# A twelfth weight piece with a home outside the ring, and h kept in the order of chunks, in a two-layer trunk with mixture-of-experts

### What does this kernel compute?

```python
def trunk(x, ...):
    h = x
    for layer in range(2):
        if layer == 0:
            h = h + gla_mixer(rmsnorm(h, gla_norm), ...)
        else:
            k, v, c = shared_kv(h, kv_norm, kv_w, kv_b_f)      # rmsnorm(h) @ kv_w
            h = h + fox_mixer(rmsnorm(h, fox_norm), k, v, c, ...)
        h = h + hier_moe(rmsnorm(h, ffn_norm[layer]), ...)
    return rmsnorm(h, final_norm)

def hier_moe(x, ...):        # x: (256, 1024)
    g_idx = top1(softmax(x @ w_coarse + b_coarse))             # one of 4 groups
    j_idx = top2(softmax((x @ w_fine + b_fine)[group g_idx]))  # two of its 8 experts
    return sum over the two experts e of
        gate_e * ((silu(x @ w_gate[e]) * (x @ w_up[e])) @ w_down[e])
    # w_gate[e], w_up[e]: 1024 x 512;  w_down[e]: 512 x 1024
```

### Which lines change?

Piece 11 of each layer's first round is taken out of the ring too. Its two halves go into two corners: `xn`, and a new tensor `nook` in which small tensors of the mixers now lie (the decay's weights, the softmax's statistics and others). It is issued once ScalarE has squared the second half of h, `xn` being where the squares are thrown. The ring's fills move by one.

`xn` is therefore no copy of h for the gather. h itself is stored in the order of chunks (element q*8+c of a row at c*128+q), the gather reads it unnormalised, and the selection is multiplied by 1/rms of each token, with a product more in each round. The combined outputs are summed in `acc` (the same memory as `xn`) from the first round on, and in the last round acc is added to h. x is loaded into `xn`, and ScalarE copies it to h in the new order.

```diff
-ANNEX = (6, 7, 10)
+ANNEX = (6, 7, 10, 11)
...
 def laps(fill):
-    return fill // RING + 1 - (sum(n <= fill for n in NO_PIECE) if fill % RING == SUMS_HOME else 0)
+    return fill // RING + 1 - sum(n <= fill and n % RING == fill % RING for n in NO_PIECE)
...
-        h8 = h[:].rearrange("p t (q c) -> p t c q", c=DC)
-        xn = sb("xn", [P, TC, DC, P])
+        h8 = h[:].rearrange("p t (c q) -> p t c q", c=DC)
+        xn = sb("xn", [P, TC, D])
+        x8 = xn[:].rearrange("p t (q c) -> p t c q", c=DC)
...
+        nook = sb("nook", [P, 2048])
...
-        half_sums = ring[:, SUMS_HOME, :].rearrange("p (a c t) -> p a c t", a=8, c=4)
+        half_sums = [ring[:, n % RING, :].rearrange("p (a c t) -> p a c t", a=8, c=4) for n in NO_PIECE[0:2]]
...
+        corners = [s.rearrange("p (j n) -> p j n", j=JB) for s in (xflat, nook[:])]
...
-        y_out = xn[:].rearrange("p t a b -> p t (a b)")
+        acc, y_out = xn, h
...
+        def by_chunks(v):
+            return v.rearrange("p (q c) -> p c q", c=DC)
+
+        def h_half(t, half):
+            return h8[:, t, :, half * HALF // DC:(half + 1) * HALF // DC]
...
             def expert_piece(ph, rd, k, held=None):
 
+                if rd.first and k == PIECES - 1 and not ph.overflow:
+                    sp.wait_ge(sem("squared"), (TC, 2 * TC + 1)[ph.layer])
+                    four = part_of_four(ph.layer, rd.times(JB), k)
+                    for half, dst in enumerate(corners):
+                        sp.dma_start(dst, four[:, :, half * HALF:(half + 1) * HALF]).then_inc(sem("half_landed"), 16)
+                    return
...
                     if k not in ANNEX:
                         n = k - in_annex(k)
-                        if n < RING:
-                            await_used(ph.base + n - RING)
-                        else:
-                            await_left(ph, first, n - RING)
+                        await_used(ph.base + n - RING)
+                    elif k == PIECES - 1:
+                        pass
...
                     if k < RING:
-                        await_left(ph, first, (1, 2, 3, 4, 5, 8, 9, 11)[k])
+                        await_left(ph, first, (0, 1, 2, 3, 4, 5, 8, 9)[k])
...
             for t in range(TC):
-                small_load(h[:, t, :], x[0, t * P:(t + 1) * P, :], f"x_in{t}")
+                small_load(xn[:, t, :], x[0, t * P:(t + 1) * P, :], f"x_in{t}")
...
                     for t in range(TC):
-                        mm = pe.matmul(b, xn[:, t, c, :], sel[:, t, :], start=(t == 0), stop=(t == TC - 1))
+                        mm = pe.matmul(b, h8[:, t, c, :], sel[:, t, :], start=(t == 0), stop=(t == TC - 1))
...
+                    in_corners = rd.first and not ph.overflow
                     for f in range(FC):
+                        if in_corners and f == FC - 1:
+                            ws.append((None, sem("half_landed"), 48 * ph.layer + 32))
+                            continue
...
-                                w = ws[f][0][:, j, n] if rd.split_down else ws[j][:, f, n]
+                                if in_corners and f == FC - 1:
+                                    w = corners[half][:, j, :]
+                                else:
+                                    w = ws[f][0][:, j, n] if rd.split_down else ws[j][:, f, n]
...
-                    pe.wait_ge(ph.sel_ready, ph.number(rd, 1))
+                    pe.wait_ge(ph.sel_ready, at_round(r, 2, 2))
...
                             for t in range(TC):
+                                pe.wait_ge(sem("h_whole"), t + 1)
                                 turn_h_before(t)
...
             spread_first("ak")
+            for t in range(TC):
+                ins = a.copy(h8[:, t, :, :], x8[:, t, :, :])
+            step(ins)
...
-            def scale(tag, t):
-                inverse(tag, t)
-                v.tensor_scalar(xn[:, t, :, :], h8[:, t, :, :], stat[:, 2, t:t + 1], None,
-                                ALU.mult).then_inc(sem("xn_ready"), 1)
...
-                    hs = h[:, t, u * HALF:(u + 1) * HALF]
-                    freed(v.tensor_tensor(hs, hs, bank(f"{tag}_y{t}{u}"), ALU.add), f"{tag}_y{t}{u}")
+                    hs = h_half(t, u)
+                    freed(v.tensor_tensor(hs, hs, by_chunks(bank(f"{tag}_y{t}{u}")), ALU.add), f"{tag}_y{t}{u}")
...
-                scale(f"m{l}", 0)
+                inverse(f"m{l}", 0)
...
-                scale(f"m{l}", 1)
+                inverse(f"m{l}", 1)
...
                     for t in range(TC):
-                        ins = v.tensor_tensor(sel4[:, t], s_bc,
+                        ins = v.tensor_tensor(wsel4[:, t], s_bc,
                                               place[:, t, cols].unsqueeze(2).to_broadcast([P, JB, SLOTS]),
                                               ALU.is_equal)
                     ins.then_inc(ph.sel_ready, 1)
-                    if rd.first and not ph.overflow:
+                    dve.wait_ge(ph.sel_ready, at_round(r, 2, 1))
+                    for t in range(TC):
+                        ins = v.tensor_scalar(sel[:, t, :], wsel[:, t, :], stat[:, 2, t:t + 1], None, ALU.mult)
+                    ins.then_inc(ph.sel_ready, 1)
+                    if early:
...
+                    if rd.last:
+                        dve.wait_ge(ph.h_added, at_round(r, QUARTERS, 0))
+                        for t in range(TC):
+                            if ph.layer == 0:
+                                ins = v.tensor_tensor(h8[:, t, :, :], h8[:, t, :, :], by_chunks(acc[:, t, :]), ALU.add)
+                            else:
+                                ins = v.tensor_tensor(by_chunks(acc[:, t, :]), h8[:, t, :, :], by_chunks(acc[:, t, :]),
+                                                      ALU.add)
+                            ins.then_inc(sem("h_whole"), 1)
...
-                        v.tensor_tensor(hs, hs, PS[:, b, :], ALU.add).then_inc(ph.h_added, 1)
+                        if early:
+                            ins = v.tensor_copy(sums, PS[:, b, :])
+                        elif rd.last and ph.layer == 0:
+                            ins = v.tensor_tensor(h_half(t, half), h_half(t, half), by_chunks(PS[:, b, :]), ALU.add)
+                        else:
+                            ins = v.tensor_tensor(sums, sums, PS[:, b, :], ALU.add)
+                        ins.then_inc(ph.h_added, 1)
```

More of the change, by code:

```diff
@@ L66 @@
 NO_PIECE = (SUMS_HOME, FOX_BASE, FOX_BASE + 8)
-assert all(n % RING == SUMS_HOME for n in NO_PIECE)
 GLA_ORDER = ["aq", "ak", "av0", "av1", "ar0", "ar1"]
@@ L200 @@
 NORMS = {"g": 0, "go": 2, "m0": 6, "f": 8, "m1": 10, "last": 12}
-XN = {"g": 1}
 TURNED = (0, 4, 5, 7)
@@ L259, in trunk @@
         upto = sb("upto", [P, 2 * P])
-        lower = sb("lower", [P, P])
         causal = sb("causal", [P, 3 * P])
@@ L266, in trunk @@
         gains = sb("gains", [P, 6, DC])
-        wa = sb("wa", [P, DC, SLOTS])
         wf = sb("wf", [P, DC, FH])
-        wa2 = sb("wa2", [P, QKW])
-        aT = sb("aT", [P, T])
         rstd_g = sb("rstd_g", [P, TC])
@@ L275, in trunk @@
         stat = sb("stat", [P, 3, 8])
-        out_gain = sb("out_gain", [DC, P])
+        nook = sb("nook", [P, 2048])
         ids = sb("ids", [1, EXTRA], I32)
@@ L302, in trunk @@
         sT = carve(9216, GH, 3 * P)
-        xflat = xn[:].rearrange("p a b c -> p (a b c)")
+        xflat = xn[:].rearrange("p t d -> p (t d)")
         lflat = la.rearrange("p a b -> p (a b)")
@@ L315, in trunk @@
             at += n
-        o_g = xn[:].rearrange("p t a b -> p t (a b)")
+        o_g = xn
         oT_g = [carve(8192, 4, T)[:, c, :] for c in range(4)] + [xT[:, c, :] for c in range(4, DC)]
@@ L323, in trunk @@
         foxT = carve(10240, DC, T)
-        half_sums = ring[:, SUMS_HOME, :].rearrange("p (a c t) -> p a c t", a=8, c=4)
+        half_sums = [ring[:, n % RING, :].rearrange("p (a c t) -> p a c t", a=8, c=4) for n in NO_PIECE[0:2]]
         p_f = carve(8192, PBUF, 3 * P)
         pT_f = carve(10240, PBUF, 3 * P)
[L330 to L338, removed]
+        gT_f = xflat.rearrange("p (m t) -> p m t", m=DC)
+        mx_f, nm_f, sum_f, inv_f = (nook[:, 32 * i:32 * (i + 1)].rearrange("p (a b) -> p a b", a=FH) for i in range(4))
+        z_f, soft_f, lf_n = (nook[:, 128 + 32 * i:128 + 32 * (i + 1)].rearrange("p (a b) -> p a b", a=TC)
+                             for i in range(3))
+        rstd_d = nook[:, 256:512].rearrange("p (a b) -> p a b", a=TC)
         rstd_bc = sb("rstd_bc", [P, T])
-        c_neg = sb("c_neg", [FH, T])
+        c_neg = nook[0:FH, 512:768]
+        lower, aT, wa2 = nook[:, 0:128], nook[:, 768:1024], nook[:, 1024:1536]
+        wa = nook[:, 1536:1792].rearrange("p (a b) -> p a b", a=DC)
+        out_gain = nook[0:DC, 128:256]
         xTf = xT[:].rearrange("p a b -> p (a b)")
@@ L367, in trunk @@
         ovb = sb("ovb", [P, EXTRA])
-        annex = [carve(SLOT * i, SLOT) for i in range(len(ANNEX))]
+        annex = [carve(SLOT * i, SLOT) for i in range(len(ANNEX) - 1)]
```

(56 more changed lines are left out.)

### Where does the old version spend its time?

How to read it: one execution, slowest core, us unless ns; L and a number is a source line. 1 busy time by engine, 2 the same in 40 slices (tenths; PEclk the granted TensorE clock), 3 DMA queues, 4 the chain that set the end, 5 groups by cost and what they waited for, 6 DMA issues and landing times.

```text
span 1194.8 us, 14179 instructions
## 1 busy us (share of the span) xinstructions
PE 862.8 (72%) x5829; PEld 477.2 (40%) x5829; DVE 299.6 (25%) x682; ACT 155.6 (13%) x346; POOL 81.1 (7%) x145
## 2 busy tenths in 40 slices
PE   7999986657473737378999999966465656565566
PEld 7886632213131313134899974521222222212132
DVE  6784420101010101010576672310101010110102
ACT  1353210000000000000311262100000000000002
POOL 2000049000000000000000000080000000000000
PEclk9999998788787878689899999997877787788879
DMA  9965799999999999999974455899999999999996
GB/s 332 292 234 228 308 415 426 427 428 428 429 428 428 428 429 429 429 426 407 387 262 142 174 197 210 359 425 427 429 427 429 428 426 430 428 429 428 428 418 239
DMA packets 66789, 444.39 MB, mean 372 GB/s; under 512 B 11753, under 2 KB 11761, under 8 KB 46258
## 3 DMA queue, kind: packets, MB, share of 16 engines
q1 hardware_dynamic: 66226, 443.67, 90.4%
q10 hardware_dynamic: 512, 0.02, 0.0%
HBM read 442.60 MB, written 1.05 MB: 371 GB/s over the span
## 4 chain that ended last, share of the span: by engine, by line
DMA 49%; PE 45%; SPq 2%; DVE 2%; issue 1%; ACT 1%; DVEq 0%
DMA ring<-in_expert_w_down_dram 17%; DMA ring<-in_expert_w_up_dram 16%; DMA ring<-in_expert_w_gate_dram 14%; PE ps L1120 10%; PE ps L898 7%; PE ps L1152 7%; PE ps L894 6%; PE ps L910 5%; PE ps L1105 2%; SPq L582 2%; DMA ring<-in_gla_w_in_dram 1%; PE ps L854 1%; PE ps L1089 1%; PE ps L1170 1%; PE ps L826 1%
## 5 line engine op out<-in xcount | busy, mean ns | idle before, releaser
L1120 PE MATMUL ps<-ring,xT 128*32 128x512 f32 x1792 | 228.8, 669 | 162.2 <-DMA ring<-in_expert_w_up_dram 147.7
L1152 PE MATMUL ps<-ring,xT 128*32 128x512 f32 x992 | 136.3, 705 | 110.4 <-DMA ring<-in_expert_w_down_dram 107.7
L1120 PEld LDWEIGHTS ps<-ring,xT 128*32 128x32 f32 x1792 | 63.4, 121 | 317.3 <-issue 271.2
L2029 DVE TENSOR_TENSOR h<-h,ps 128x512 f32<-128x512 f32 x64 | 44.0, 687 | 296.1 <-PE ps L1170 296.1
L2016 DVE TENSOR_TENSOR xT<-xT,ps 128x512 f32<-128x512 f32 x16 | 11.0, 689 | 415.2 <-PE ps L1120 394.5
L1152 PEld LDWEIGHTS ps<-ring,xT 128*32 128x32 f32 x992 | 35.5, 127 | 196.2 <-issue 161.7
L1089 PE MATMUL ps<-area,xn 128*128 128x128 f32 x512 | 64.7, 287 | 25.4 <-DVE area L1992 16.5
L1089 PEld LDWEIGHTS ps<-area,xn 128*128 128x128 f32 x512 | 61.6, 200 | 38.6 <-DVE h L2029 21.2
L1170 PE MATMUL ps<-xT,rstd_bc 128*128 128x512 f32 x128 | 59.6, 606 | 0.7 <-ACT xT L1450 0.7
L898 PE MATMUL ps<-ring 128*128 128x128 f32 x448 | 55.1, 281 | 0.5 <-DVE ring L1639 0.4
L898 PEld LDWEIGHTS ps<-ring 128*128 128x128 f32 x448 | 53.7, 197 | 1.2 <-issue 0.6
(11 more groups left out here) (270 smaller groups left out, 863.2 us busy)
## 6 DMA issues: line engine op xcount, KB each, us to landing
ring<-in_expert_w_gate_dram SPq DMA_DIRECT2D x62, 2048.0 KB, 19.2
ring<-in_expert_w_up_dram SPq DMA_DIRECT2D x62, 2048.0 KB, 20.3
ring<-in_expert_w_down_dram SPq DMA_DIRECT2D x60, 2048.0 KB, 21.6
ring<-in_gla_w_in_dram SPq DMA_DIRECT2D x5, 2048.0 KB, 15.1
ring<-in_kv_w_dram SPq DMA_DIRECT2D x4, 2048.0 KB, 20.1
ring<-in_fox_w_in_dram SPq DMA_DIRECT2D x4, 2048.0 KB, 19.7
ring<-in_gla_w_out_dram SPq DMA_DIRECT2D x2, 2048.0 KB, 11.5
area<-in_expert_w_gate_dram SPq DMA_DIRECT2D x2, 2048.0 KB, 9.9
```

Of the source, the lines that this page charges most:

```text
L1120: mm = pe.matmul(PS[quarter(j), a, :], xgT[:, c, quarter(j)], ws[j][:, c, :], start=(c == 0), stop=(c == DC - 1))
L1152: mm = pe.matmul(PS[quarter(j), 2 + half, :], hidT[:, f, quarter(j)], w, start=(f == 0), stop=(f == FC - 1))
L2029: v.tensor_tensor(hs, hs, PS[:, b, :], ALU.add).then_inc(ph.h_added, 1)
```

### How long did it take before?

| what | value |
|---|---|
| median of 3 runs | 1194.74 us (1193.5 to 1195.29) |
| the profiled execution's own time | 1196.56 us |
| span of the profile | 1194.8 us |
| busy: PE, DVE, ACT, POOL | 72%, 25%, 13%, 7% |
| mean granted TensorE clock | 0.875 |
| moved from HBM | 442.6 MB, mean 371 GB/s over the span |
| chain that ended last | DMA 49%, PE 45%, the rest 6% |

### Faster or slower?

Run time stayed within half a per cent, down by 0.37%.

The changed kernel takes 1191.01 us (median of 7 runs, 1189.41 to 1192.87) against 1195.29 us of the kernel before in the same session: ratio 0.9963, 95% interval 0.9952 to 0.9975, so 3.0 to 5.7 us faster. The forecast was 1185.5 us (1182.5 to 1189.5). As times the two intervals are 3.0 to 5.7 and 4.9 to 8.1 us; 9.4 us is in neither.

The account below looks back on a forecast made before the run. The weight stream (DMA at 429 GB/s) was taken as the bound in the expert rounds. Filling a 4.7 us hole in each of two layers gives 9.4 us: 1194.7 - 9.4 + 0.2 = 1185.5 us, range 1182.5 to 1189.5.

Parts of the forecast that it names:

- The stream is the bound, and the hole is 4.7 us: Expert rounds: weight DMA at 429 GB/s bounds; the twelfth piece fills a 4.7 us standstill before each layer's first round.
- The second round does not starve: Second round: down pieces issued 7.7 us before the last up piece landed; 4.7 us of that is used up.
- The scaling of the selection matters in no DMA-bound round: Each round: two small products, about 0.5 us; about cancelled in the router by VectorE's shed passes, no matter in DMA-bound rounds.
- The new order of h, the sums apart and the copy of x cost little: Copy of x hidden under TensorE's projection; VectorE sheds two 1.15 us router passes; strided adds priced within 0.2 us.
- Strided adds and rows of 2 KB cost 0.2 us: Strided adds and the 2 KB rows may together cost 0.2 us, added to the forecast time.
- The way to the other side: Strided PSUM adds and longer selection take the 3 us slack left, mixers lose 1 us each: about 1197 us; slower 0.03.

### Why was the prediction right in direction and wrong in size?

The cause of what was measured: the twelfth piece fills the hole ahead of each first round and brings the stream of weights forward by 4.75 us, and a new hole in each second round, 1.2 us in layer 0 and 2.6 us in layer 1, takes back 3.8 us of the 9.5 that two layers would give. That leaves 5.7 us. Measured were 1191.01 against 1195.29 us (ratio 0.9963), and in a second session 1189.49 against 1195.74 (0.9945): 4.4 and 6.6 us by the ratios.

**The stream is the bound, and the hole is 4.7 us: right.** It was forecast that the piece fills a standstill of 4.7 us ahead of each first round. From 145 to 155 us the kernel before moved 52 and 374 GB/s, the changed one 386 and 447, which is 4.75 us of a stream of 428.

**The second round does not starve: wrong, and this is the step that failed.** The forecast took 7.7 us of slack, from the issue of the second round's down pieces (188.98) to the landing of the last up piece (196.66), and had 3 us of it left after the change. Both ends were read wrongly. The stream is dry when its bytes are through, not when its last piece is reported. In the kernel before it ran after the standstill from about 150.3 us with nine pieces of 4.9 us, so to 194.4 us. And an issue is not yet data: after the issue at 148.76 us the rate was 25 GB/s to 150 and 307 to 152, so data moved some 1.5 us behind it. The down pieces' data would move at 190.5, and the slack was 194.4 - 190.5 = 3.9 us, less than the 4.7 us that the change takes. The Trainium skill, page "DMA: Bandwidth & Descriptors", section "Queues, rings and completion order", says that a transfer is split over the rings of up to 16 engines and that completion across transfers is not first in, first out. The 2.3 us between 194.4 and 196.66 would fit shares of a transfer that end at different times, but no run here looks at a single ring. Later pieces in the queues are not needed for such a lag: with three combine matmuls of each first round done twice in the changed kernel, the down pieces were issued only at 191.95, the stream fell to 262, 82 and 16 GB/s in the three microseconds ahead of it, and the last up piece was reported at 192.12.

Counted this way, the holes come out of the traces. In the changed kernel the bytes are through at 194.4 - 4.7 = 189.7 us and data moves again at 189.24 + 1.5 = 190.7, a hole of 1.0 us in layer 0 (the windows lack 1.2). In layer 1 the issue is 1.6 us later in the round, so 2.6 us (the windows lack 2.6). With the matmuls doubled it is 191.95 + 1.5 - 189.7 = 3.8 us in layer 0 (the windows lack 3.7).

The runs bear it out. Three of the matmuls that combine the outputs done twice in each first round, 5.2 us of TensorE's time in two layers, cost the kernel before next to nothing (1195.27 against 1194.58 us, ratio 1.0004) and cost the changed kernel its gain (1195.49 us, ratio 1.0004). Counted from the restart or the first piece of the round, the down pieces of layer 0 are issued 2.1 us later in the one and 2.7 in the other, with 438 GB/s from 188 to 192 us in the one and 197 in the other.

**The scaling of the selection matters in no DMA-bound round: wrong in the second round.** The forecast priced it at about 0.5 us in each round and then left it out of the sum. It took 0.71 us there, all of it ahead of the gather (TensorE stood for 2.52 us, before for 1.78). In layer 1 the gather ran for most of its time at half clock (granted 0.57 from 784 to 788 us), 5.46 against 3.83 us. Those 2.3 us (0.71 + 1.63) are free as long as there is slack: with the corners taken out again and the rest of the change left in, both were in the trace, the stream did not break, and the kernel took 1194.59 us, as before (1.0004). With the corners they are most of the hole in layer 1 (2.3 of 2.6 us). No run took the scaling alone away from the changed kernel.

**The new order of h, the sums apart and the copy of x cost little: right.** The kernel with the corners taken out and all the rest of the change left in bounds this at 1.7 us, with 0 inside the interval.

**Strided adds and rows of 2 KB cost 0.2 us: the price had no row behind it, was low for the rows, and did not matter.** The corners load at 386 GB/s, which against 428 is 5 x (1 - 386/428) = 0.5 us in each layer and is already in the 4.75 us. With rows of 4 KB they load at 410, the hole behind them takes the difference back, and the time is that of the changed kernel (1189.1 against 1189.49 us).

**The way to the other side** was named as a hole that moves into the second round. That happened, but it gave back 3.8 of 9.5 us, not all, and the mixers lost nothing: 1197 us was far off. It should have moved the middle of the forecast and not only its margin.

Two things stay open. With each next round's selection computed ahead of the present round's four sums the holes vanished from the trace (422 and 431 GB/s), and yet the kernel took 1188.5 us (ratio 0.9953), which is not clear of the changed kernel. The stream of its trace stayed 2.1 us ahead of the changed kernel's to the end, but TensorE began on the last up pieces only 1.15 us sooner and took 9.94 us over them against 9.00, at half clock for longer, so that 0.2 us was left. Why those pieces were reported no sooner isn't known, nor whether every run loses the lead in this way. And why the clock falls in layer 1's second gather and not in layer 0's isn't known: the stand ahead of it was 2.5 us in both. With the matmuls doubled the stand was longer, 3.30 us, and the gather took 3.83 us.

### What carries over to other kernels?

A buffer that fills a hole in a transfer stream moves the next wait nearer by as much: look for the next point at which the stream needs a release, and count its slack from the moment when the bytes run out (start of the stream plus bytes over rate) to the moment when data moves again (issue plus the lag between issue and data), not to the landing of a piece. Doubling a short piece of work that can be repeated without changing the result, in both kernels, measures such a slack directly: what is free in one and paid in full in the other shows where the gain went. Work that was off the path while there was slack has to be priced again once the slack is spent. And a lead in the stream is worth only what is left of it behind the last product that waits for the stream.

### What did the runs show of the hardware?

The two scalings of the selection and the pair of comparisons are small operations of 128 x 128 each, and their price depends on where they stand: the pair of comparisons took 0.48 us in the router, where GpSimd did nothing from 142 to 146 us, and 0.99 us in the second round, where GpSimd was busy beside it (9.12 of the 10 us from 175 to 185). The same held in both kernels. But GpSimd's busy share alone does not set the price: with the matmuls doubled the kernel before had it busy for 9.20 of these 10 us, and the pair took 0.49 us in layer 0 and 1.58 in layer 1. The pair that follows took the longer time in layer 0 instead, 1.36 us. No run took GpSimd's work away, so that the two engines get in each other's way, by which instructions happen to meet, is only the likely reason.

The half clock in the second gather of layer 1 came at the same place in four traces of three kernels (the changed one twice, the one without corners, the one with rows of 4 KB), 5.46 us each time, with a stand of 2.5 us ahead of it. It came in neither trace of the kernel before (stands of 1.75 and, with the matmuls doubled, 2.36 us), nor with the selection ahead (0.78 us), nor in the changed kernel with the matmuls doubled (3.30 us). It goes with the sequence of work and is hardly chance, though the length of the stand alone doesn't explain it.
